# Neighbourhood attention layer: the tokens' columns before the value slabs, two pairs' scores ahead of the last one

## What was changed

TensorE makes the tokens' columns before the first value slab instead of after the second. It spreads the keys' root before the third value slab instead of after it. It issues the first two steps of the attention (the scores of two pairs of heads) between the third and the last value slab. ScalarE and VectorE follow: VectorE copies the columns first, evacuates the first half of the values and then makes the low part of slab `s + 12`; it does steps 0 and 1 of the attention, evacuates the second half of the values, makes one low part, does step 2, makes the next low part and goes on. ScalarE makes the high part of slab `s + 14` after its steps 0 and 1.

```diff
--- before.py
+++ after.py
@@ -804,21 +804,23 @@
                 head_sums("na", 1, b)
                 project(s + 7)
                 head_sums("na", 2, b)
+                token_columns()
                 out = [bank() for _ in range(TT)]
                 value_part(out, s + 8, 0)
                 head_sums("na", 3, b)
                 value_part(out, s + 9, 1)
-                token_columns()
-                out = [bank() for _ in range(TT)]
-                value_part(out, s + 10, 0)
                 pe.wait_ge(norm_ready, normed + 4)
                 spread_heads(k)
-                value_part(out, s + 11, 1)
-                pe.wait_ge(norm_ready, c.up(norm_ready, 8))
                 step = attention("na", NA_HEADS,
                                  lambda h, tt: [(na_q[half64(h), h // 2, tt * P:(tt + 1) * P], na_k[half64(h), h // 2, :])],
                                  lambda h, kt: na_v[:, kt, h * NA_DIM:(h + 1) * NA_DIM])
-                for i in range(NA_HEADS // 2 + 3):
+                out = [bank() for _ in range(TT)]
+                value_part(out, s + 10, 0)
+                pe.wait_ge(norm_ready, c.up(norm_ready, 8))
+                step(0)
+                step(1)
+                value_part(out, s + 11, 1)
+                for i in range(2, NA_HEADS // 2 + 3):
                     step(i)
                 pe.wait_ge(ot_ready, ot_base + NA_HEADS // 2)
                 out_projection(s + 12)
@@ -1314,13 +1316,17 @@
                     if j == 4:
                         root(T, 64)
                 c.up(sq_taken, 6)
+                c.up(var_ready)
                 ahead(s + 8)
                 root(T, 64)
-                skip_stat()
+                n_stat[0] += 1
                 c.up(evac, 4)
-                ahead(s + 9, 3)
+                ahead(s + 9, 2)
                 step = attention(NA_HEADS, "na")
-                for i in range(NA_HEADS // 2 + 3):
+                step(0)
+                step(1)
+                ahead(s + 11)
+                for i in range(2, NA_HEADS // 2 + 3):
                     step(i)
                 complete(gain, evac, s + 12)
 
@@ -1646,10 +1652,11 @@
                 else:
                     own(v.scalar_tensor_tensor(out, bank, factor, over(rstd[:, :], 2), ALU.mult, ALU.mult), evac)
 
-            def columns():
-
-                q = n_stat[0] % 2
-                n_stat[0] += 1
+            def columns(q=None):
+
+                if q is None:
+                    q = n_stat[0] % 2
+                    n_stat[0] += 1
                 dve.wait_ge(stat_done, c.up(stat_done))
                 own(v.tensor_copy(rstdT[:, :], stat[q][:, 0, 0:TT]), var_ready)
 
@@ -1954,19 +1961,23 @@
                         head_norms([(pair(na_q, m), "na_q") for m in range(4)])
                     lows(s + j)
                 c.up(sq_ready, 8)
+                columns(q)
                 lows(s + 8)
                 k = variance(T, NA_DIM, rows=64)
-                lows(s + 9)
-                columns()
+                n_stat[0] += 1
                 inverse_root(k, T, signal=root_ready, rows=64)
                 values(s + 9, na_v, 2 * T, 0)
-                lows(s + 10)
+                lows(s + 9)
                 head_norms([(pair(na_k, m), "na_k") for m in range(4)])
-                values(s + 11, na_v, 2 * T, 2 * T)
-                lows(s + 11)
                 dve.wait_ge(bias_masked, NA_HEADS)
                 step = attention(NA_HEADS, "na", NA_DIM ** -0.5, lambda h: backwards(na_b[:, h].rearrange("p a r k -> p (a r) k")))
-                for i in range(NA_HEADS // 2 + 4):
+                step(0)
+                step(1)
+                values(s + 11, na_v, 2 * T, 2 * T)
+                lows(s + 10)
+                step(2)
+                lows(s + 11)
+                for i in range(3, NA_HEADS // 2 + 4):
                     step(i)
                 residual(s + 12, gain)
```

## What the kernel has to compute

```python
def _na_mixer(h, w_in, q_norm, k_norm, rpb, w_out):
    ...
    q, k, v = jnp.split(h @ w_in, 3, axis=-1)
    ...
    q = _rms_norm(q.reshape(shp), q_norm)
    k = _rms_norm(k.reshape(shp), k_norm)
    ...
        s = jnp.einsum('bqhd,brkhd->bhqrk', q_r, k_blk).astype(jnp.float32) * scale
        ...
        s = jnp.where(col_mask[:, None, :], s + bias, NEG_INF)
        p = jax.nn.softmax(s.reshape(B, NA_HEADS, GRID_W, win_r * GRID_W), axis=-1)
        ...
        return jnp.einsum('bhqrk,brkhd->bqhd', p, v_blk)
    ...
    return o @ w_out
```

## Baseline

| | |
|---|---|
| time, median of 3 runs | 3547.88 us (3544.23 to 3551.97) |
| the profiled execution | 3551.49 us, span 3549.7 us |
| busy over the span | PE 3448.8 us (97%), VectorE 2437.5 (69%), ScalarE 1512.0 (43%) |
| second value slab on TensorE | 860.10 to 865.97 us, granted clock 1.00 |
| third value slab | begins 873.42 us; granted clock 0.50 from 874 to 878 us |
| last value slab | 884.29 to about 891.7 us; granted clock 0.81 from 886 to 892 us |
| attention, 896 to 938 us | VectorE busy 34.42 us, TensorE 29.12, ScalarE 26.33; granted clock 0.84 |

### One profiled run, no edit

How to read it: one execution, slowest core, us unless ns; L and a number is a source line. 1 busy time by engine, 2 the same in 40 slices (tenths; PEclk the granted TensorE clock), 3 DMA queues, 4 the chain that set the end, 5 groups by cost and what they waited for, 6 DMA issues and landing times.

```text
span 3549.7 us, 66114 instructions
## 1 busy us (share of the span) xinstructions
PE 3448.8 (97%) x27753; PEld 3324.0 (94%) x27753; DVE 2437.5 (69%) x2671; ACT 1512.0 (43%) x1501; POOL 191.3 (5%) x148
## 2 busy tenths in 40 slices
PE   8999999999899999999999999999999999999999
PEld 8998899997699998699999889999989999999899
DVE  7678667665666667566767866766777666677766
ACT  4364434343534434443436333434444343344433
POOL 0000012000000000000000000000331000024100
PEclk9999999999999999999999999999999999999999
DMA  6553375554154554155554335455433545543454
GB/s 247 180 179 124 105 230 181 190 177 144 71 190 177 190 186 148 64 186 187 178 189 168 119 118 184 173 189 188 166 143 143 190 175 196 185 178 132 154 190 166
DMA packets 98920, 592.62 MB, mean 167 GB/s; under 512 B 25684, under 2 KB 26836, under 8 KB 27736
## 3 DMA queue, kind: packets, MB, share of 16 engines
q1 hardware_dynamic: 97280, 586.34, 46.7%
q10 hardware_dynamic: 1496, 4.20, 0.3%
HBM read 588.40 MB, written 2.11 MB: 166 GB/s over the span
## 4 chain that ended last, share of the span: by engine, by line
PE 88%; DVE 6%; ACT 3%; issue 2%; DMA 1%; SPq 0%; DVEq 0%; ACTq 0%
PE prod L425 21%; PE prod L426 20%; PE prod L427 20%; PE acc L426 7%; PE acc L425 7%; PE acc L427 7%; ACT high L1121 2%; DVE work L1840 1%; DVE low L1565 1%; PE acc L988 1%; PE stat L773 0%; PE acc L783 0%; DMA work<-start 0%; PE stat L626 0%; PE acc L615 0%
## 5 line engine op out<-in xcount | busy, mean ns | idle before, releaser
L425 PE MATMUL prod<-xh,high 128*128 128x256 f32 x5752 | 1620.0, 282 | 15.8 <-DVE low L1580 12.1
L1565 DVE TENSOR_TENSOR low<-raw,high 128x2048 fp32r<-128x2048 f32 x537 | 1243.0, 2315 | 550.7 <-ACT high L1121 548.7
L426 PE MATMUL prod<-xl,high 128*128 128x256 f32 x5752 | 1618.4, 281 | 0.0
L427 PE MATMUL prod<-xh,low 128*128 128x256 f32 x5752 | 1613.5, 281 | 0.0
L1121 ACT ACTIVATE high<-raw 128x2048 fp32r<-128x2048 f32 x550 | 1049.6, 1911 | 988.5 <-PE prod L427 539.6
L425 PEld LDWEIGHTS prod<-xh,high 128*128 128x128 f32 x5752 | 1087.1, 189 | 34.7 <-issue 26.6
L427 PEld LDWEIGHTS prod<-xh,low 128*128 128x128 f32 x5752 | 1086.8, 189 | 0.0
L426 PEld LDWEIGHTS prod<-xl,high 128*128 128x128 f32 x5752 | 1086.1, 189 | 0.6
L426 PE MATMUL acc<-ends,high 128*128 128x256 f32 x2112 | 593.1, 281 | 0.0
L427 PE MATMUL acc<-ends,low 128*128 128x256 f32 x2112 | 591.1, 280 | 0.0
L425 PE MATMUL acc<-ends,high 128*128 128x256 f32 x2112 | 588.4, 279 | 0.0
(11 more groups left out here) (224 smaller groups left out, 2793.3 us busy)
## 6 DMA issues: line engine op xcount, KB each, us to landing
raw<-stream SPq DMA_DIRECT2D x550, 1024.0 KB, 4.8
work<-rpb SPq DMA_DIRECT2D x16, 256.0 KB, 6.4
work<-bias_shifted ACTq DMA_DIRECT2D x2, 1024.0 KB, 4.8
cst<-consts SPq DMA_DIRECT2D x1, 1050.0 KB, 11.4
x<-x_in SPq DMA_DIRECT2D x1, 1024.0 KB, 5.3
raw<-stream SPq DMA_DIRECT2D x2, 512.0 KB, 7.2
work<-bias_by_distance ACTq DMA_DIRECT2D x2, 512.0 KB, 4.6
bias_shifted<-work ACTq DMA_DIRECT2D x1, 1024.0 KB, 5.1
```

Source lines behind the costliest of these rows:

```text
L425: nc.tensor.matmul(out, wh, ah, start=start, stop=False, **kw)
L426: nc.tensor.matmul(out, wh, al, start=False, stop=False, **kw)
L427: return nc.tensor.matmul(out, wl, ah, start=False, stop=stop, **kw)
L1565: v.tensor_tensor(low[:, s % LOW, :], raw[:, s % RAW, :], high[:, s % HIGH, :].bitcast(F32), ALU.subtract).then_inc(low_ready, 1)
```

## On the chip

New time over old: 0.9965, so close to no change.

The changed kernel took 3538.57 us (median of nine runs, 3533.07 to 3541.29), the kernel before in the same comparison 3550.57 us. The ratio is 0.9965, with an interval of 0.9957 to 0.9974: 12.0 us by the medians, 9 to 15 us by the interval.

What follows compares the result with a forecast made beforehand. TensorE bounds the whole run, but idles 7.0 us at the change; VectorE bounds the attention almost throughout. Attention starts 18 us sooner, part is paid back, 10.1 us remain: 3547.9 - 10.1 = 3537.8, say 3538 us, range 3530 to 3545.

Steps and rivals of the forecast that it cites:

- the 7.0 us wait: TensorE idle at the third slab of value weights until VectorE evacuates the first half of the values; said to nearly vanish.
- the keys' root be spread near the end of the second slab: Ahead of the third value slab: keys' root ends near 866.6 us, when the second slab ends too; spreading takes 2.9 us.
- 7.4 us each: Time given to the third and the last value slab on TensorE, at a partly halved clock.
- the sum: Times added from the root's end at 866.6 us to the second low part's end at 896.8, before 906.94: 10.1 us saved.
- case of full clock: Third and last value slabs at full clock: both 1.5 us shorter, the gain nears 13 us.
- case of half clock throughout: Value slabs at half clock throughout: the gain is about 7 us.
- wait 1.6 us for the last slab: VectorE, done with two attention steps at 884.9 us, waits 1.6 us until TensorE ends the last slab at 886.5.
- paid back: Part of the 18 us earlier attention start lost to VectorE's evacuation (1.6 us) and low parts (first 2.3) between attention steps.
- carried the lead at step 3 to the end: Every later attention step follows VectorE, so the 10.1 us saved by then stays to the kernel's end.
- strongest way to a loss: Interleaved scores and slabs keep TensorE's clock low; eight attention steps some 2 us longer, about 3554 us; chance of slower 0.04.
- with the columns taken early: Ahead of the third value slab: taking the columns early lets the keys' root end near 866.6 us.

## Review

### Why the prediction was right in the main, and where it missed

The forecast was 3538 us, 10.1 us under the kernel before, with a range of 3530 to 3545 and 0.77 for faster by over 0.2%. Measured were 3538.57 us beside 3550.57, 12.0 us and 0.35% less; the traces place 13.4 us of gain in the second layer, in the stretch from the evacuation of the last keys' slab to the first statistics product of the next feed-forward part: 116.1 us before, 102.7 after.

The main cause: before the change TensorE stood idle for 7.0 us ahead of the third slab of value weights, because VectorE evacuated the first half of the values only behind a low part (for whose input it stood idle for 4.15 us itself), the copy of the tokens' columns and the keys' root. TensorE then ran the last two value slabs partly at half clock, in 8.0 and 7.4 us. After the change the wait is 0.4 us and each slab takes 5.9 us. 6.6 us of waiting and 3.6 us of clock make 10.2; with the early scores taken out of the changed kernel, its stretch was 105.6 us against 116.1 before, 10.5 us less. The early scores bring the other 2.9 us, to 102.7 (one trace each); alone, on the kernel before, they brought nothing (116.5 us).

Point by point:

- The forecast said that the 7.0 us wait would nearly vanish and the keys' root be spread near the end of the second slab. It did: 0.4 us of wait, and the root ended 14.3 us into the stretch, where the forecast had put it at 14.1.
- It gave the third and the last value slab 7.4 us each, from the last slab of the kernel before, which followed the spreading at a partly halved clock. That term was mis-sized: both took 5.9 us at a granted clock of 1.00, 3.1 us less together. It is nearly the whole difference at step 3 of the attention (each step takes one pair of heads), for which the sum gave 44.3 us into the stretch and the trace shows 41.2. The sum's own case of full clock, a gain near 13 us, was the one that came. Its case of half clock throughout, a gain of about 7 us, counted the loss of one slab only: 24 matmuls at 0.43 us each make 10.3 us, 2.9 more than the 7.4 of the sum, and VectorE waits for both slabs, which leaves about 4 us.
- It let VectorE wait 1.6 us for the last slab. There was no such wait: the slab ended at 886.19 us and VectorE's step 1 at 886.42.
- It paid back an evacuation of 1.6 us and two low parts of 2.3 us between the steps of the attention. The trace shows these three, with 1.53, 2.29 and 2.29 us.
- It carried the lead at step 3 to the end. The lead at step 3 was 13.2 us; from there to the last low part of the attention's output both kernels took 31.4 us, and the layer kept 13.4 us.
- It named as the strongest way to a loss that the clock would stay low into the attention and bind its steps to TensorE. A little of it came: the granted clock was 0.54 from 898 to 905 us, and the products, transposes and scores of one step took 1.9 to 2.1 us each. The matmuls were as slow at 888 and at 919 us. But the kernel before had three such places too (at 900, 915 and 929 us), and VectorE, which bounds the steps, waited 0.29 us for scores over all of them, 0.44 us before.
- It said that the root could end early "with the columns taken early". That reason holds in part. Nothing needs the columns early: with TensorE making them behind the second slab again, and VectorE copying them behind the root, the stretch was 102.2 us, 0.5 less than in the changed kernel. What counts is what stands ahead of the root in VectorE's order. First the low part: with that one line moved in the kernel before, the wait fell from 7.0 to 3.2 us and the stretch to 111.4. Then the columns: in that same kernel VectorE still stood idle for 2.61 us ahead of the root until they came. The rest, by the difference between the kernels, is the early spreading, as TensorE works 2.9 us on it while VectorE evacuates; no run moved the spreading alone.

The Trainium skill, "PSUM — Partial Sum Buffer", section "Engine vs sequencer instructions", says that VectorE's queue is strict first-in, first-out. The traces agree: in the kernel before, VectorE stood idle for 4.15 us until the input of a low part for the output projection's first slab was there, though the columns' matmuls had ended at 866.49 us, 1.6 us before it began that low part, and the root and the evacuation followed behind. With the low part moved behind them the evacuation began 3.7 us sooner.

That the time landed within 1 us of the forecast is in part luck. The forecast subtracted from 3547.88 us, the median of three runs; nine runs gave 3550.57. A gain of 12.0 us from there and one of 10.1 from the first median end in nearly the same place.

What stays open is the fall of the clock inside the last slab of the kernel before (885 to 888 us). No idle time stood directly ahead of it, only the 2.96 us spreading of the root behind a full slab. With the low part moved it was there too (7.4 us); with the early scores alone it was not (5.9 us), although the third slab had been slow there and a wait of 4.2 us stood in between. No run isolates what lowers it, so of the 3.6 us the 2.1 us of the third slab are tied to the idle time by three traces with it (7.4 to 8.0 us) and three without (5.9), and the 1.5 us of the last slab are gone in all three traces without that wait, but also in one of the three with it.

### What to carry to other kernels

Where an engine waits for an evacuation, look at what stands ahead of it in the evacuating engine's own order: a product for a buffer that is needed far later belongs behind it, and short work of the waiting engine that needs no bank (here the spreading of a root, 2.9 us) belongs into the gap. Filling a second engine's idle time by issuing its inputs early was worth what it filled (2.9 us here), and that only once the values that those inputs depend on are ready early as well; alone it gave nothing. A small instruction is best left in a gap that exists anyway (here 0.5 us in one trace each), so long as nothing more urgent stands behind it in its engine's order.

### What the runs showed of the hardware

- An idle time of 7 us cost TensorE more than itself: the next slab's first ten matmuls started every 0.43 us instead of 0.23, 2.1 us more. An idle time of 3.2 us still slowed eight of them, 1.5 us more. The slab then took 8.0 and 7.4 us instead of 5.9.
- The clock also fell without idle time directly ahead: to 0.50 from 885 to 888 us, in the last value slab of the kernel before, and to 0.72 on average from 846 to 852 us in the changed kernel, in a projection that follows on a spreading. Behind that first spreading of this layer (eight rows wide, 2.9 us) the following projection ran partly at the lower clock in the kernel before, the changed kernel, the one without early scores and the one with late columns. In the one with the low part moved and the one with early scores alone VectorE's wait for that slab was 5.28 us instead of 6.83 to 6.87. Nothing in the order of the work differs up to there, so executions differ by 1.5 us in a single place, which may be part of why nine runs of one kernel spread over 8 us.
- VectorE took its work in the order of its program, though later work was ready: it stood idle for 4.15 us ahead of a low part, the last 1.6 of them with the columns that it copied next already made.
